# Mixture-of-experts weights gathered as float32 instead of from a bf16 copy

## The diff under test

The buffers `wgu` and `wds` and the 96 copies are gone. The gathers read the float32 inputs and write bf16 tiles. Gate and up weights lie in two tensors, so one gather of `Wgu` becomes two, each into one half of the tile, and its semaphore counts 32 for each block. A gather that was for a new expert read 16 KB and 8 KB rows of bf16; it now reads two rows and one row of 16 KB of float32.

```diff
-    wgu = dtmp("wgu", [32 * 128, 8192], BF16)
-    wds = dtmp("wds", [32 * 128, 4096], BF16)
+    weg_v = w_eg_d.rearrange("e p k n -> (e p) (k n)")
+    weu_v = w_eu_d.rearrange("e p k n -> (e p) (k n)")
+    wed_v = w_ed_d.rearrange("e p k n -> (e p) (k n)")
...
-        def cast_weights(pool, first, last):
-            for n in range(first, min(last, 96)):
-                if n >= 4:
-                    pool.wait_ge(d_cast[n % 4], 16 * (n // 4))
-                pool.dma_start(out=cast_list[n][0], in_=cast_list[n][1]).then_inc(d_cast[n % 4], 16)
...
                 for n in range(NTA):
-                    step = NTA * r + n
-                    cast_weights(pool, 96 * step // (2 * NTA), 96 * (step + 1) // (2 * NTA))
...
-        def gather_w(pool, t, wt, src, done):
+        def gather_w(pool, t, wt, col, src, done):
             b = blk_of(t)
-            pool.indirect_dma_start(out=wt[t % NSTR][:, :], out_offset=None, in_=src[:, :],
+            pool.indirect_dma_start(out=wt[t % NSTR][:, col:col + 4096], out_offset=None, in_=src[:, :],
                                     in_offset=bass.IndirectOffsetOnAxis(ap=widx[:, b:b + 1], axis=0),
                                     bounds_check=last_w, oob_is_err=False).then_inc(done[t % NSTR], 16)
+
+        def gather_gu(pool, t):
+            gather_w(pool, t, Wgu, 0, weg_v, d_wgu)
+            gather_w(pool, t, Wgu, 4096, weu_v, d_wgu)
...
-            for i in range(4):
-                pool.wait_ge(d_cast[i], 16 * 24)
             for t in range(NSTR):
-                gather_w(pool, t, Wgu, wgu, d_wgu)
-                gather_w(pool, t, Wd, wds, d_wd)
+                gather_gu(pool, t)
+                gather_w(pool, t, Wd, 0, wed_v, d_wd)
...
-                pe.wait_ge(d_wgu[t % NSTR], 16 * (t // NSTR + 1))
+                pe.wait_ge(d_wgu[t % NSTR], 32 * (t // NSTR + 1))
```

More of the change, by code:

```diff
@@ L543, in build @@
         d_tokb, d_wdt = sem("d_tokb"), sem("d_wdt")
-        d_cast = [sem("d_cast%d" % i) for i in range(4)]
         s_pre0, s_cmm, s_cev, s_tap, s_silu2 = sem("s_pre0"), sem("s_cmm"), sem("s_cev"), sem("s_tap"), sem("s_silu2")
@@ L1437, in expert_pool @@
                 pool.wait_ge(s_xu, t - NSTR + 1)
-                gather_w(pool, t, Wgu, wgu, d_wgu)
+                gather_gu(pool, t)
                 if t >= NSTR + 1:
                     pool.wait_ge(s_xd, t - NSTR)
-                    gather_w(pool, t - 1, Wd, wds, d_wd)
+                    gather_w(pool, t - 1, Wd, 0, wed_v, d_wd)
             pool.wait_ge(s_xd, NB - NSTR)
-            gather_w(pool, NB - 1, Wd, wds, d_wd)
+            gather_w(pool, NB - 1, Wd, 0, wed_v, d_wd)
             for s in range(NSTR):
-                pool.wait_ge(d_wgu[s], 16 * NPS)
+                pool.wait_ge(d_wgu[s], 32 * NPS)
                 pool.wait_ge(d_wd[s], 16 * NPS)
```

## What the kernel has to compute

```python
# t: (tokens, 1024); here 4096 tokens per core, top 2 experts of one group of 8
order = jnp.argsort(e_flat)                       # assignments sorted by expert
# rows: the sorted tokens, padded to blocks of 128 rows; blk_exp: the expert of each block
def expert_block(args):
    xb, e = args
    return (jax.nn.silu(xb @ w_eg[e]) * (xb @ w_eu[e])) @ w_ed[e]
y_rows = lax.map(expert_block, (rows, blk_exp)).reshape(n_rows, d)
y = jax.ops.segment_sum(y_rows.astype(f32) * row_gate[:, None], row_tok,
                        num_segments=n_tok + 1)[:n_tok]
```

## The kernel as it stood

| what | value |
|---|---|
| time, median of 2 runs | 4318.79 us (4290.48 to 4347.1) |
| time of the profiled execution | 4274.81 us |
| its span | 4273.3 us (cores 4230.0 to 4273.3) |
| TensorE, VectorE, ScalarE, GpSimd busy | 56%, 40%, 33%, 33% |
| DMA moved | 643.83 MB, mean 151 GB/s |

### Its profile

The page is one execution under the profiler, slowest core; times in us unless marked ns, Lnnn a source line. Parts: engine busy times, 40 slices in busy tenths (PEclk is TensorE's granted clock), DMA queues, the critical chain, the costliest instruction groups (busy, mean ns, idle before and its releaser), DMA issues.

```text
span 4273.3 us, 47156 instructions; the slowest of 8 cores (4230.0 to 4273.3 us)
## 1 busy us (share of the span) xinstructions
PE 2377.6 (56%) x11654; PEld 1218.6 (29%) x11654; DVE 1714.3 (40%) x2765; ACT 1390.9 (33%) x2810; POOL 1396.8 (33%) x1471
## 2 busy tenths in 40 slices
PE   5568885934555435555255556555611889996000
PEld 1244432412222112222133333333310444453000
DVE  1139995126556445566222222222240223332333
ACT  2335651014544335544223233323300222222111
POOL 1230000025444445445223322332215223333665
PEclk8789997966677666676576666667655999998555
DMA  6445423378887897877912212221118898877554
GB/s 223 148 137 181 145 89 111 118 169 117 119 123 111 136 173 115 124 114 119 175 60 84 89 52 81 89 89 62 72 65 287 277 328 273 278 260 266 197 201 167
DMA packets 211002, 643.83 MB, mean 151 GB/s; under 512 B 37292, under 2 KB 83884, under 8 KB 186424
## 3 DMA queue, kind: packets, MB, share of 16 engines
q0 software_dynamic: 64688, 267.54, 32.0%
q1 hardware_dynamic: 146056, 373.28, 25.1%
HBM read 749.54 MB, written 297.01 MB: 245 GB/s over the span
## 4 chain that ended last, share of the span: by engine, by line
PE 39%; DVE 15%; issue 14%; DMA 13%; POOL 8%; ACT 7%; another core or an unknown queue 2%; ACTq 1%; DVEq 1%; SPq 1%; POOLq 0%
PE ps_bank L977 9%; PE ps_bank L1486 5%; DVE sb_acc L730 5%; PE ps_bank L1175 4%; DMA sb_hsblk<-hs_sorted 4%; PE ps_bank L1159 3%; PE ps_bank L1506 3%; DMA sb_xt<-x 3%; DMA sb_B_tok<-tok_s 2%; POOL sb_of L1611 2%; POOL sb_of L1614 2%; ACT sb_Rb L1009 2%; PE ps_bank L420 2%; PE ps_bank L792 1%
## 5 line engine op out<-in xcount | busy, mean ns | idle before, releaser
L977 PE MATMUL ps_bank<-sb_Rb,sb_masks 128*128 128x512 f32 x512 | 382.7, 918 | 356.7 <-ACT sb_Rb L1009 356.7
L1486 PE MATMUL ps_bank<-sb_Wgu,sb_hTx 128*128 128x512 bf16 x1536 | 354.0, 384 | 11.9 <-DMA sb_Wgu<-wgu,sb_widx 10.9
L1040 DVE TENSOR_TENSOR sb_MTb<-sb_Eb,sb_cbm 128x512 bf16<-128x512 f32 x256 | 175.0, 683 | 340.7 <-ACT sb_Eb L1016 340.5
L730 DVE SCALAR_TENSOR_TENSOR sb_acc<-sb_pre,sb_cpar,sb_acc 128x4356 f32<-128x4356 bf16 x64 | 304.3, 4755 | 7.1 <-DVE sb_acc L730 0.5
L1009 ACT ACTIVATE sb_Rb<-sb_masks,sb_dts 128x128 f32<-128x128 f32 x1024 | 305.7, 387 | 0.0
L977 PEld LDWEIGHTS ps_bank<-sb_Rb,sb_masks 128*128 128x128 f32 x512 | 147.0, 302 | 549.2 <-issue 549.2
L1025 ACT CAST sb_h<-sb_h 128x256 bf16<-128x256 f32 x264 | 93.0, 405 | 592.2 <-DVE sb_h L1069 575.6
L614 PE MATMUL ps_bank<-sb_uT,sb_wcb 128*128 128x512 bf16 (+1 forms) x1152 | 261.3, 384 | 21.1 <-DMA sb_wcb<-w_in 12.0
L956 POOL TENSOR_TENSOR sb_tmpb<-sb_xs_tok,sb_rp 128x256 f32<-128x256 bf16 x128 | 89.6, 700 | 492.2 <-DVE sb_yout L1055 492.2
L1133 POOL TENSOR_TENSOR sb_x1t<-sb_x1t,sb_xt 128x1024 f32<-128x1024 f32 x32 | 74.9, 2342 | 441.4 <-DVE sb_x1t L1259 441.4
L1486 PEld LDWEIGHTS ps_bank<-sb_Wgu,sb_hTx 128*128 128x128 bf16 x1536 | 147.9, 99 | 176.3 <-issue 21.7
(11 more groups left out here) (233 smaller groups left out, 4697.6 us busy)
## 6 DMA issues: line engine op xcount, KB each, us to landing
y_sorted<-sb_yblk SPq DMA_DIRECT2D x96, 512.0 KB, 7.9
sb_xt<-x SPq DMA_DIRECT2D x64, 512.0 KB, 7.6
wgu<-w_eg POOLq DMA_DIRECT2D x32, 1024.0 KB, 14.9
wgu<-w_eu POOLq DMA_DIRECT2D x32, 1024.0 KB, 14.2
wds<-w_ed POOLq DMA_DIRECT2D x32, 1024.0 KB, 14.2
sb_wm<-w_mod SPq DMA_DIRECT2D x12, 2048.0 KB
hs_sorted<-sb_zt SPq DMA_DIRECT2D x6, 4096.0 KB, 18.6
sb_hsblk<-hs_sorted SPq DMA_DIRECT2D x96, 256.0 KB, 9.2
```

Of the source, the lines that this page charges most:

```text
L730: dve.scalar_tensor_tensor(out=ab[:, :], in0=pb[:, tap:tap + CL], scalar=cpar[:, cc, tap:tap + 1], in1=ab[:, :], op0=ALU.mult, op1=ALU.add ...
L977: pe.matmul(banks[2 * c + 1][:, :], lhsT=masks[:, 1 if c % 2 == 0 else 3, :], rhs=Rb[c][n % 2][:, :], start=True, stop=True).then_inc(s_sm ...
L1040: dve.tensor_tensor(out=MTb[c][n % 2][:, :].rearrange("p (r l) -> p r l", l=128), in0=Eb[c][:, :].rearrange("p (r l) -> p r l", l=128), in ...
L1486: mm = pe.matmul(dst[:, :], lhsT=hTb[t % 2][:, kc, :], rhs=Wgu[t % NSTR][:, off + kc * 512:off + (kc + 1) * 512], start=(kc == 0), stop=(k ...
```

## Expected

The core's 16 DMA engines, nearly full in the expert stage with TensorE's limit close by, were taken to bound the change: 4319 + 330 (float32 gathers) - 80 (copies removed) = 4569 us, predicted as 4570 us, range 4400 to 4760 us.

## On the chip

Slower: a run takes 6.4% more time than it did.

The changed kernel takes 4571.45 us (median of 2 runs, 4564.9 to 4578.0) where the kernel before took 4318.79 us: slower, with a ratio of 1.0636 (95% interval 1.0581 to 1.069). The profiled execution has a span of 4563.2 us, on core 3; the other cores lie between 4488.7 and 4542.8 us.

The account below looks back on a forecast made before the run.

Parts of the forecast that it names:

- The limit: Expert stage: TensorE 94 to 97% busy and DMA engines nearly full, so added DMA time soon becomes waiting.
- The price of a float32 gather: Expert stage gathers: 692 us of the engines at best, twice as now; 922 us at the copies' price.
- the lower bound: Expert stage: gathers cost twice as much as now, 692 us; with SyncE's 221 us the stage needs 913 us of engines.
- The loss: Expert stage, about 690 us before, needs 913 to 1143 us of the engines; +330 us taken.
- The gain of the removal: Scan without copies: about half of 153 us of load waits (twice 42 to 44, and 67) back, 80 us.
- The sum: Whole kernel: 4319 + 330 - 80 = 4569 us, predicted as 4570 us.
- The strongest way to the other side: Expert stage: gather limited by bytes written, stage grows 20 us or less, 4260 us; chance of within 2% 0.08.

## Review

### Why the prediction was right, and which terms were off

**The main cause.** The change makes the weight gathers read twice as many bytes in the one stage whose DMA engines were nearly full. On core 3, the slowest core after, the gathers took 688 us of the 16 DMA engines where the bf16 gathers had taken 327 us, and the expert stage grew from 640 to 960 us. When the rounding gathers read only half of each float32 row, the loss was gone (4260.2 us), and with the old copies kept and only the gathers changed the kernel took 4588.3 us, 7.1% over the 4283.5 us of the kernel before on the same chip.

**The limit.** The prediction said that TensorE and the DMA engines lay close together in the expert stage, so that more DMA time would soon become waiting. The trace agrees: TensorE fell from 189 to 195 us busy in 200 to 127 to 167 us, while the DMA engines stood at 0.85 to 1.00. On core 3 the engines' time grew by some 360 us (from 535 us of a 640 us stage to 897 us of 960 us) and the stage by 321 us; the rest went into the slack that had been left.

**The price of a float32 gather.** It was put between twice today's (692 us of the engines) and the price of the copies that rounded beside the scan (922 us). The measured 688 us lie at the lower bound, though on another core, with somewhat fewer bytes; against the same core's own 327 us it is 2.1 times as much. The runs show why: gathers of 8 KB rows took 315 us of the engines as bf16 and 319 us as float32 rounded to half the bytes, so what counts is what is read. The copies cost more per MB than the gathers; that this is their write to DRAM was only argued.

**The loss, where two errors cancelled.** The prediction had the stage last 690 us and need 913 to 1143 us of the engines after the change. From this it took 330 us as the loss and called it nearer the lower bound. It is not: 690 + 330 = 1020 us is close to the middle. It stands for 799 us of gathers, 1020 less the 221 us of SyncE's queue, and they took 688 us. At its lower bound, which came out, the same sum gives only 913 - 690 = 223 us. What made up for this is the base of the sum. The 690 us took in some 60 us behind the last expert product; on core 3 the products themselves had lasted 640 us. And the engines are not full to the last in the stage after: 897 us of their time took 960 us. So the loss, 321 us in the stage and 305 us for the kernel with the gathers changed alone (ratio 1.0712), was near 330 us by luck in its size, though its cause was right.

**The gain of the removal, the other term that was mis-sized.** The prediction expected 80 us back from the missing copies: half of 153 us in which the kernel waits for loads at the start, in the middle and at the end of the scan. On the same core the waits fell by 30 us, from 144 to 114 us, and the removal alone gave 28 us (4255.4 against 4283.5 us, ratio 0.9935). From 67 to 90% of each wait is there without any copies (28.91, 27.02 and 57.89 us after; 38.96, 40.49 and 64.19 us before). The waits were made of SyncE's own loads for the most part: in the 45 us from 1475 us on core 3 before, around the second wait, its queue moved 11.12 MB and the copies' queue 0.81 MB.

**The sum.** 4570 us was forecast and 4571.45 us measured, closer than its terms. The gain was 52 us too large, the loss 25 us too large, and the starting point of 4319 us was high: the same kernel took 4283.5 us in 17 later runs. These errors cancel in part, so the hit to within 2 us is luck. The ratio of the change, 1.0636, is borne out by its parts: 1.0712 for the gathers times 0.9935 for the removal gives 1.0642.

**The strongest way to the other side** was a rounding gather limited by what it writes, with hardly any cost. It is refuted: on core 0 float32 gathers that wrote 50.26 MB took 319 us of the engines and bf16 gathers that wrote 99.78 MB took 315 us, with equal bytes read.

**What a prediction from the page could not weigh.** The 16 engines of a core are not the whole limit. With the other seven cores sending their tokens to two experts each, and so gathering little, core 0 paid 5.3 us per MB in place of 6.3, and its stage took 779 us in place of 891 us. With bf16 gathers the same step took it from 3.07 to 2.80 us per MB and from 624 to 596 us. So of the 267 us that core 0's stage lost, 183 us stay without the other cores' gathers. The Trainium skill, HBM Reference, section Specifications (TRN2), says that the two cores of a memory domain share its bandwidth and that a core which streams alone gets more than its share; the direction of these runs agrees. The rate per core can be compared: counting the float32 gathers by what they read (203 MB) and SyncE's 74 MB, core 0 moved 277 MB in 891 us, 311 GB/s, with all cores gathering, and 277 MB in 779 us, 356 GB/s, otherwise. The same section of the Trainium skill gives about 358 GB/s as the share of each core, and neither stage was above it as a whole. Short stretches were: in the middle of the scan of the changed kernel core 3 moved 367 GB/s from 1452 to 1480 us, with its engines busy for 0.93 of the time. Whether the core's own engines or the memory hold the 356 GB/s of the stage stays open: the recorded packet times contain both, and the other cores still loaded rows and stored results.

### What to carry to other kernels

Ask where a transfer's bytes are paid, not only how many passes there are. A copy that halves the bytes is cheap where the DMA engines have room (here the 96 copies beside the scan cost 28 us in all), and it pays in the stage that is full: it saved some 305 us there. The GB/s of a profile that counts written bytes hides what a rounding transfer reads, so work with the engines' time per MB, and check that sum against the length of the stage itself, from its first to its last product, on the same core.

### What the runs showed beside this

The rounding copies from DRAM to DRAM cost more than rounding gathers into SBUF. Between 940 and 1440 us of the kernel before, the copies' queue took 71.4% of the engines for 43.54 MB written on core 1, 8.2 us per MB, and 63.4% for 44.17 MB on core 3, 7.2 us per MB; the rounding gathers took 6.2 to 6.4 us per MB with all cores gathering. The price differs between cores too, though all ran the same copies.

TensorE's granted clock followed its waits. In the expert stage it was, as an average over its two levels of 1.2 and 2.4 GHz, 0.97 to 1.00 of the upper one in the windows where TensorE worked 189 to 195 of 200 us, and 0.82 to 0.91 where it worked 127 to 167 us. The gate and up products took 418 ns on average in place of 384 ns, and on core 3 all products of the stage together 647 us in place of 583 us. It is read here as a consequence of the waits and not as a second cause, since the DMA engines stood at 93% over the stage and faster products would have waited longer; no run separated the two.

The page's line of bytes read from the memory does not show what the gathers read. It says 749.54 MB for the kernel before and 850.20 MB after, and the same two figures for the runs in which seven of the eight cores gathered almost nothing, one of them profiled on such a core. Between float32 gathers and bf16 gathers (850.20 and 548.21 MB, both without copies) it differs by 302 MB. That is what the weights of 96 experts take less in bf16, one for each block, while the gathers' queue of core 0 moved only 102 MB in the stage. So it counts every gather whole, with the rows that are skipped. The packets, bytes and shares of the queues are what was moved.
